# Retention scores of the first 128 keys as three products of high and low parts, behind the values' second half in every head

## The chip, the cores and the metric

The kernel runs on one core of one Trainium2 chip. The metric is the device time of one execution in microseconds; the time of a kernel is the median over its runs. A profiled execution gives a span (first to last instruction of the core) and, a little longer, its own time.

## The reference, cut to what matters

The program computes a retention layer, a latent attention layer and a hybrid layer in a row, on 256 tokens of width 1024, in float32. Only the retention layer is touched. It has four heads, each with keys and queries of 256 and values of 512 columns, and works in two chunks of 128 tokens:

```python
q = _rope(q, ROPE_BASE_A)
k = _rope(k, ROPE_BASE_A) * (DK_A ** -0.5)
...
scores = jnp.einsum('bhcd,bhed->bhce', qi, ki) * dmat
inner = jnp.einsum('bhce,bhev->bhcv', scores, vi)
```

The kernel computes the same sums without the running state: the scores of the first 128 keys with all 256 queries, and of the second 128 keys with the second 128 queries, each times a table of decays.

## The kernel before, in words

**Parts.** Most products are not plain float32. An operand is split into a high part of a shorter type (F32R) and the rest, a low part, and a product becomes three: high by high, high by low, low by high (`mm3`, lines 412 to 417). ScalarE (ACT) makes the high part by a copy, VectorE (DVE) the low part by a subtraction.

**Units.** Weights come in units of 1 MB, numbered from 0, through a ring of four slots. SyncE (SP) loads unit u when the low part of unit u-4 is made (`load`); `act_hi` makes its high part when it has landed and unit u-4 is used up; `dve_lo` makes its low part; TensorE (PE) uses it and counts `w_used`. ACT and DVE work three units ahead of PE (`AHEAD`).

**A head of the retention layer** uses six units: queries, keys, values' first and second half, gates' first and second half (u to u+5, with u = 6h for head h). On PE (`pe_retention`): queries and keys, the transposes of the head before (not in head 0), values' first half, values' second half, gates' first half, the product of scores and values ("inner", nine matmuls), gates' second half. The scores (`pe_retention_scores`, line 633) stand between the halves of the values in heads 1 to 3, and behind the second half in head 0. They are four plain float32 matmuls: two for the first keys, with 256 columns each, and two for the second keys, with 128 columns.

**Around the scores.** ACT copies queries and keys out of PSUM (`a_raw`, line 1196); POOL multiplies by the sine (line 2293), DVE by the cosine, and DVE makes the rotated `a_qk` in two instructions (lines 1697 and 1698), the second of which signals `a_rope`. PE's scores wait for `a_rope`. DVE then multiplies the scores by the decays (`a_sm`, line 1708, waits for `a_scored`), ACT makes their high part (line 1207), DVE their low part (line 1715), and PE's inner product waits for that. Every engine works its list strictly in the order written: in head 0, DVE makes the low part of unit 4 between line 1698 and line 1708 and that of unit 5 behind line 1708; in heads 1 to 3 it makes the low parts of units u+5 and u+6 between lines 1698 and 1708. ACT makes the high parts of units u+5 and u+6 one behind the other, ahead of the values' high parts (line 1205).

Of the kernel before, what the change touches and what calls it, by code (L numbers as in the profile page):

```python
# [4 lines left out]
F32 = mybir.dt.float32  # L5
F32R = mybir.dt.float32r
ACT = mybir.ActivationFunctionType
ALU = mybir.AluOpType
AX = mybir.AxisListType

P = 128
D = 1024
S = 256
# [29 lines left out]
AHEAD = 3  # L43
# [25 lines left out]

    "turned", "turned_hi", "turned_lo", "norm_turned", "norm_hi", "norm_lo", "rs_var", "rs_std",  # L70

    "a_raw", "a_sin", "a_rope", "a_scored", "a_sm", "a_sm_hi", "a_sm_lo", "a_v_hi", "a_v_lo", "a_inner", "a_o", "a_gate", "a_gated0", "a_gated1",
    "a_oturned", "a_oT_hi", "a_oT_lo",

    "o_prod", "ln_t0", "ln_t1",
# [148 lines left out]
def place_retention(k):  # L224
    k.top = k.phase
    k.a_oT = [k.place("a_oT_hi", [P, WA // P, S], F32R, at=k.phase), k.place("a_oT_lo", [P, WA // P, S], F32R)]
    k.a_raw = k.place("a_qk_raw", [P, 4, S])
    k.a_tcos = k.place("a_tcos", [P, 4, S])
    k.a_tsin = k.place("a_tsin", [P, 4, S])
    k.a_qk = k.place("a_qk", [P, 4, S])  # L230
    k.a_sm = k.place("a_scores", [P, 3 * P])
    k.a_smp = [k.place(f"a_scores_{n}", [P, 3 * P], F32R) for n in ("hi", "lo")]
    k.a_v = [k.place(f"a_v_{n}", [P, NT, DVA], F32R) for n in ("hi", "lo")]
    k.a_g = k.place("a_gate", [P, NT, DVA])
    k.a_o = k.place("a_o", [P, NT, DVA])
    k.a_st = k.place("a_stats", [P, NT, 6])
    k.a_mv = k.place("a_mv", [P, NT, 2])
    k.a_rs = k.place("a_rs", [P, NT])
    k.a_tmp = [k.place(f"a_tmp{n}", [P, NT])[:, :] for n in range(2)]
    k.a_rope = k.place("ropeA", [P, 2, S])  # L240
    k.a_decay = k.place("decay", [P, HA, 3 * P])
    k.lnw = [k.place("lnw0", [P, 2, D])]
    k.a_first = k.place("a_first", [P, KD, 3, S], at=k.at["a_oT_hi"])
    k.a_warm = k.place("a_warm", [P, 1, S], F32R, at=k.at["a_o"])
# [346 lines left out]
def pe_retention(k, h):  # L591
    T, s, ps = k.T, k.s, k.ps
    u = U_RET + 6 * h

    if h:
        T.wait_ge(s["a_raw"], 2 * h)
        T.wait_ge(s["a_sm"], h)
    if h == 0:
        pe_first_head(k)
    else:  # L600
        for half in range(2):
            feature_major(k, u + half, k.xT, KD, DKA, halves(ps[:, half, :]))
    if h:
        T.wait_ge(s["a_gated0"], h)
        T.wait_ge(s["a_gated1"], h)
        pe_turn_head(k, h - 1, (2, 3))

    if h:
        T.wait_ge(s["a_v_lo"], NT * h)
    else:  # L610
        T.wait_ge(s["x_lo"], len(PARTS))
    v_out = [ps[:, 4 + t, :] for t in range(NT)]
    token_major(k, u + 2, k.xT, 0, 4, 512, v_out, True, False)
    if h:
        pe_retention_scores(k, h)
    token_major(k, u + 3, k.xT, 4, 4, 512, v_out, False, True)
    if h == 0:
        pe_retention_scores(k, h)

    g_out = [ps[:, 2 + t, :] for t in range(NT)]  # L620
    if h:
        T.wait_ge(s["a_oT_lo"], 2 * h)
    token_major(k, u + 4, k.xT, 0, 4, 512, g_out, True, False)
    T.wait_ge(s["a_v_lo"], NT * (h + 1))
    T.wait_ge(s["a_sm_lo"], h + 1)
    for bank, block, t, first, last in ((6, 0, 0, True, True), (7, 1, 0, True, False), (7, 2, 1, False, True)):
        m = mm3(k, ps[:, bank, :], tuple(z[:, block * P:(block + 1) * P] for z in k.a_smp), tuple(z[:, t, :] for z in k.a_v),
                first, last)
    m.then_inc(s["a_inner"], 1)
    token_major(k, u + 5, k.xT, 4, 4, 512, g_out, False, True)  # L630


def pe_retention_scores(k, h):
    T, s = k.T, k.s
    T.wait_ge(s["a_rope"], h + 1)
    for e, cols in enumerate((slice(0, 2 * P), slice(2 * P, 3 * P))):
        for n in range(2):
            m = T.matmul(k.ps[:, 0, cols], k.a_qk[:, 2 + n, e * P:(e + 1) * P], k.a_qk[:, n, e * P:2 * P],  # L638
                         start=e == 0 and n == 0, stop=n == 1, skip_group_check=True)
    m.then_inc(s["a_scored"], 1)  # L640


# [543 lines left out]
def act_retention(k, h):  # L1186
    A, s, ps = k.A, k.s, k.ps
    u = U_RET + 6 * h
    act_hi(k, u + AHEAD)
    if h:  # L1190
        act_hi(k, u + 1 + AHEAD)
    A.wait_ge(s["w_used"], u + 2)
    if h:
        A.wait_ge(s["a_rope"], h)
    for n in range(2):
        A.activation(k.a_raw[:, 2 * n:2 * n + 2, :], ps[:, n, :].rearrange("p (k s) -> p k s", k=2), ACT.Copy).then_inc(s["a_raw"], 1)
    if h:
        act_turned_head(k, h - 1, (2, 3))
    else:
        act_hi(k, u + 1 + AHEAD)  # L1200
    act_hi(k, u + 2 + AHEAD)
    act_hi(k, u + 3 + AHEAD)
    A.wait_ge(s["w_used"], u + 4)
    for t in range(NT):
        A.activation(k.a_v[0][:, t, :], ps[:, 4 + t, :], ACT.Copy).then_inc(s["a_v_hi"], 1)
    A.wait_ge(s["a_sm"], h + 1)
    A.activation(k.a_smp[0][:, :], k.a_sm[:, :], ACT.Copy).then_inc(s["a_sm_hi"], 1)
    act_hi(k, u + 4 + AHEAD)
    act_hi(k, u + 5 + AHEAD)
    act_root(k, ROOT["ret"] + h, k.a_tmp)  # L1210
    A.wait_ge(s["w_used"], u + 6)
    for t in range(NT):
        m = A.activation(k.a_g[:, t, :], ps[:, 2 + t, :], ACT.Silu)
    m.then_inc(s["a_gate"], 1)


def act_turned_head(k, h, banks):
# [464 lines left out]
def dve_retention(k, h):  # L1682
    V, s, ps, own = k.V, k.s, k.ps, k.v_own
    u = U_RET + 6 * h
    cos, sin = (k.a_rope[:, n:n + 1, :].broadcast_to([P, 4, S]) for n in range(2))
    qk, tcos, tsin = k.a_qk, k.a_tcos, k.a_tsin
    dve_lo(k, u + AHEAD)
    if h:
        dve_lo(k, u + 1 + AHEAD)
        dve_turned_head(k, h - 1, (2, 3))  # L1690
    if h == 0:
        V.wait_ge(s["ropeA_in"], 16)
    V.wait_ge(s["a_raw"], 2 * h + 2)
    own.mark(V.tensor_tensor(tcos[:, :, :], k.a_raw[:, :, :], cos, ALU.mult))
    V.wait_ge(s["a_sin"], h + 1)
    own.wait()
    V.tensor_tensor(qk[:, 0::2, :], tcos[:, 0::2, :], tsin[:, 1::2, :], ALU.subtract)
    V.tensor_tensor(qk[:, 1::2, :], tcos[:, 1::2, :], tsin[:, 0::2, :], ALU.add).then_inc(s["a_rope"], 1)
    if h == 0:
        dve_lo(k, u + 1 + AHEAD)  # L1700
        V.wait_ge(s["decay_in"], 16)
    else:
        dve_lo(k, u + 2 + AHEAD)
        dve_lo(k, u + 3 + AHEAD)
    V.wait_ge(s["a_scored"], h + 1)
    if h:
        V.wait_ge(s["a_sm_lo"], h)
    V.tensor_tensor(k.a_sm[:, :], ps[:, 0, 0:3 * P], k.a_decay[:, h, :], ALU.mult).then_inc(s["a_sm"], 1)
    if h == 0:
        dve_lo(k, u + 2 + AHEAD)  # L1710
    for t in range(NT):
        V.wait_ge(s["a_v_hi"], NT * h + t + 1)
        V.tensor_tensor(k.a_v[1][:, t, :], ps[:, 4 + t, :], k.a_v[0][:, t, :].bitcast(F32), ALU.subtract).then_inc(s["a_v_lo"], 1)
    V.wait_ge(s["a_sm_hi"], h + 1)
    V.tensor_tensor(k.a_smp[1][:, :], k.a_sm[:, :], k.a_smp[0][:, :].bitcast(F32), ALU.subtract).then_inc(s["a_sm_lo"], 1)
    if h == 0:
        dve_lo(k, u + 3 + AHEAD)
    dve_lo(k, u + 4 + AHEAD)
    dve_lo(k, u + 5 + AHEAD)

    V.wait_ge(s["a_inner"], h + 1)
    for t in range(NT):
        own.mark(V.bn_stats(k.a_st[:, t, :], ps[:, 6 + t, :]))
    own.wait()
    for t in range(NT):
        own.mark(V.bn_aggr(k.a_mv[:, t, :], k.a_st[:, t, :]))
    own.wait()
    dve_root(k, ROOT["ret"] + h, k.a_mv[:, :, 1], k.a_rs[:, :], 1e-5, k.a_tmp)
    for t in range(NT):
        m = V.tensor_scalar(k.a_o[:, t, :], ps[:, 6 + t, :], k.a_mv[:, t, 0:1], k.a_rs[:, t:t + 1], ALU.subtract, ALU.mult)  # L1730
    m.then_inc(s["a_o"], 1)
    V.wait_ge(s["a_o"], h + 1)
    V.wait_ge(s["a_gate"], h + 1)
    V.tensor_tensor(k.a_o[:, 1, :], k.a_o[:, 1, :], k.a_g[:, 1, :], ALU.mult).then_inc(s["a_gated1"], 1)
# [550 lines left out]
def pool_program(k):  # L2285
    G, s = k.G, k.s
    G.wait_ge(s["ropeA_in"], 16)
    sin = k.a_rope[:, 1:2, :].broadcast_to([P, 4, S])
    for h in range(HA):
        G.wait_ge(s["a_raw"], 2 * h + 2)  # L2290
        if h:
            G.wait_ge(s["a_rope"], h)
        G.tensor_tensor(k.a_tsin[:, :, :], k.a_raw[:, :, :], sin, ALU.mult).then_inc(s["a_sin"], 1)
        G.wait_ge(s["a_gate"], h + 1)
        G.wait_ge(s["a_o"], h + 1)
        G.tensor_tensor(k.a_o[:, 0, :], k.a_o[:, 0, :], k.a_g[:, 0, :], ALU.mult).then_inc(s["a_gated0"], 1)
# [146 lines left out]
```

## Time and profile before

| | us |
|---|---|
| median of 3 runs | 870.85 (870.79 to 871.14) |
| the profiled execution, its own time | 871.64 |
| its span | 870.1 |
| PE busy | 865.6 |
| DVE busy | 604.2 |
| ACT busy | 485.5 |
| POOL busy | 101.6 |

The granted clock of TensorE has the digit 9 (90% or more) in all of the 40 slices, and its mean over the span is 1.00. In the rows below, a timeline line has the start, the time from the first start to the last end of what is merged in it, the engine, the source line, the operation, the tiles written and read, the shapes and the count; behind it, in brackets, stands idle time just before it and what ended it. Instructions of an engine overlap in their ends, so the spacing of starts is what one costs in a row of them. PEld is the load of the stationary operand, which runs beside PE. A plain float32 matmul leaves two records, so the four of a head are eight.

### The profile page before, as it was taken

What the parts mean: (1) busy time and instruction counts of PE and PEld (TensorE: products, weight loads), DVE (VectorE), ACT (ScalarE), POOL (GpSimd) and SP (SyncE); (2) the same over time, 40 slices, a digit from 0 to 9 for tenths busy, and PEclk for the clock granted to TensorE, in tenths of its full rate; (3) what the DMA queues carried; (4) which work ended last, traced back from release to release, by engine and by line L of the source; (5) the groups of instructions that cost most, each with busy time, mean ns of one, the idle gap of its engine ahead of it and who ended that gap; (6) DMA issues with size and microseconds to landing.
All of it is one profiled execution on the core that took longest, in us unless ns stands there. A gap on an engine that the chain in (4) does not pass through costs nothing.

```text
span 870.1 us, 13537 instructions
## 1 busy us (share of the span) xinstructions
PE 865.6 (99%) x5639; PEld 781.5 (90%) x5639; DVE 604.2 (69%) x885; ACT 485.5 (56%) x678; POOL 101.6 (12%) x50
## 2 busy tenths in 40 slices
PE   9999999999999999999999999999999999999998
PEld 8898898888999999999888999999999888888887
DVE  5976666559687777778578688788966676664442
ACT  6555445443656666666437667997744555553330
POOL 0110101000000000000000000225000045551000
PEclk9999999999999999999999999999999999999999
DMA  9844554653554444455564555333446555555520
GB/s 345 325 162 188 193 195 169 227 170 109 191 189 131 156 154 154 156 197 188 176 252 165 186 189 188 103 127 111 146 168 218 195 192 194 186 184 199 194 86 24
DMA packets 24829, 154.05 MB, mean 177 GB/s; under 512 B 3136, under 2 KB 3776, under 8 KB 8640
## 3 DMA queue, kind: packets, MB, share of 16 engines
q1 hardware_dynamic: 23024, 148.71, 48.3%
q10 hardware_dynamic: 1584, 3.96, 1.4%
q8 instruction: 44, 0.72, 0.3%
q0 software_dynamic: 160, 0.52, 0.1%
q14 instruction: 17, 0.14, 0.0%
HBM read 152.13 MB, written 1.05 MB: 176 GB/s over the span
## 4 chain that ended last, share of the span: by engine, by line
PE 98%; DMA 1%; SPq 0%; ACT 0%; issue 0%; DVE 0%; ACTq 0%
PE ps L415 26%; PE ps L417 26%; PE ps L416 26%; PE ps L506 6%; PE ps L509 3%; DMA a_first<-in_k_part 1%; PE ps L559 1%; PE ps L522 1%; PE ps L560 1%; PE ps L741 1%; PE ps L566 1%; PE ps L907 1%; PE ps L935 1%; PE ps L638 1%; PE ps L751 1%; PE ps L924 1%
## 5 line engine op out<-in xcount | busy, mean ns | idle before, releaser
L1596 DVE TENSOR_TENSOR w_lo_ring<-w_raw,w_hi_ring 128x2048 fp32r<-128x2048 f32 (+2 forms) x143 | 312.1, 2191 | 144.9 <-ACT w_hi_ring L1110 144.6
L1110 ACT ACTIVATE w_hi_ring<-w_raw 128x2048 fp32r<-128x2048 f32 (+2 forms) x143 | 260.2, 1827 | 110.4 <-PE ps L417 104.9
L415 PE MATMUL ps<-xT_hi,w_hi_ring 128*128 128x256 f32 x512 | 145.6, 284 | 0.0
L416 PE MATMUL ps<-xT_lo,w_hi_ring 128*128 128x256 f32 x512 | 143.4, 280 | 0.0
L417 PE MATMUL ps<-xT_hi,w_lo_ring 128*128 128x256 f32 x512 | 143.2, 280 | 0.0
L415 PEld LDWEIGHTS ps<-xT_hi,w_hi_ring 128*128 128x128 f32 x512 | 96.6, 189 | 0.8
L416 PEld LDWEIGHTS ps<-xT_lo,w_hi_ring 128*128 128x128 f32 x512 | 96.7, 189 | 0.2
L417 PEld LDWEIGHTS ps<-xT_hi,w_lo_ring 128*128 128x128 f32 x512 | 96.6, 189 | 0.0
L415 PE MATMUL ps<-w_hi_ring,xT_hi 128*128 128x512 f32 (+1 forms) x224 | 86.7, 387 | 0.0
L417 PE MATMUL ps<-w_hi_ring,xT_lo 128*128 128x512 f32 (+1 forms) x224 | 86.0, 384 | 0.0
L416 PE MATMUL ps<-w_lo_ring,xT_hi 128*128 128x512 f32 (+1 forms) x224 | 85.9, 384 | 0.0
L506 PE MATMUL ps<-xw,w_hi_ring 128*128 128x512 f32 x240 | 75.4, 395 | 0.0
L2322 POOL TENSOR_TENSOR c_fT_lo<-c_fr,c_fT_hi 128x512 fp32r<-128x512 f32 x16 | 46.0, 2875 | 131.5 <-ACT c_fT_hi L1584 131.5
L509 PEld LDWEIGHTS ps<-xw,w_lo_ring 128*128 128x128 f32 x240 | 45.1, 188 | 10.7
L416 PE MATMUL ps<-w_lo_ring,c_fT_hi 128*128 128x512 f32 (+1 forms) x130 | 50.2, 386 | 0.0
L415 PE MATMUL ps<-w_hi_ring,c_fT_hi 128*128 128x512 f32 (+1 forms) x130 | 50.2, 386 | 0.0
L417 PE MATMUL ps<-w_hi_ring,c_fT_lo 128*128 128x512 f32 (+1 forms) x130 | 50.1, 386 | 0.0
L417 PEld LDWEIGHTS ps<-w_hi_ring,xT_lo 128*128 128x128 f32 x224 | 42.0, 188 | 8.3
L415 PEld LDWEIGHTS ps<-w_hi_ring,xT_hi 128*128 128x128 f32 x224 | 42.1, 188 | 7.8
L416 PEld LDWEIGHTS ps<-w_lo_ring,xT_hi 128*128 128x128 f32 x224 | 42.1, 188 | 7.8
L509 PE MATMUL ps<-xw,w_lo_ring 128*128 128x256 f32 x240 | 47.1, 278 | 0.0
L415 PE MATMUL ps<-b_qlatT_hi,w_hi_ring 128*128 128x256 f32 x144 | 41.1, 285 | 0.0
(359 smaller groups left out, 1811.3 us busy)
## 6 DMA issues: line engine op xcount, KB each, us to landing
w_raw<-in_a_w_in SPq DMA_DIRECT2D x21, 1024.0 KB, 4.9
w_raw<-in_w_ff_in SPq DMA_DIRECT2D x16, 1024.0 KB, 4.7
w_raw<-in_w_ff_out SPq DMA_DIRECT2D x16, 1024.0 KB, 4.8
w_raw<-in_b_w_uq SPq DMA_DIRECT2D x16, 576.0 KB, 4.5
w_raw<-in_a_w_out SPq DMA_DIRECT2D x8, 1024.0 KB, 4.9
w_raw<-in_b_w_gate SPq DMA_DIRECT2D x8, 1024.0 KB, 4.8
w_raw<-in_kv_w_up SPq DMA_DIRECT2D x8, 1024.0 KB, 4.8
w_raw<-in_b_w_out SPq DMA_DIRECT2D x8, 1024.0 KB, 5.0
```

Source lines behind the costliest of these rows:

```text
L415: k.T.matmul(out, lh, rh, start=start, stop=False, skip_group_check=True)
L416: k.T.matmul(out, lh, rl, start=False, stop=False, skip_group_check=True)
L417: return k.T.matmul(out, ll, rh, start=False, stop=stop, skip_group_check=True)
L506: k.T.matmul(out, wh[:, n, c * P:(c + 1) * P], xw[:, n, :, :].rearrange("p a s -> p (a s)"), start=n == 0, stop=False, skip_group_check=True)
L509: m = k.T.matmul(out[:, 0:S], wl[:, n, c * P:(c + 1) * P], xw[:, n, 0, :], start=False, stop=n == KD - 1, skip_group_check=True)
L522: m = k.T.transpose(bank[:, (2 * n + t) * P:(2 * n + t + 1) * P], src(t, 2 * pair + n), k.ident[:, :])
L559: T.matmul(out, xh[:, n, tokens], wh[:, n, :], start=n == 0, stop=False, skip_group_check=True)
L560: T.matmul(out, xh[:, n, tokens], wl[:, n, :], start=False, stop=False, skip_group_check=True)
L566: m = T.matmul(out, xl[:, n, tokens], wh[:, n, :], start=False, stop=False, skip_group_check=True)
L1110: k.A.activation(k.hi[:, in_slot(u)], k.raw[u % RING][:, 0:size(u)], ACT.Copy).then_inc(k.s["w_hi"], 1)
L1596: k.V.tensor_tensor(k.lo[:, in_slot(u)], k.raw[u % RING][:, 0:size(u)], k.hi[:, in_slot(u)].bitcast(F32), ALU.subtract).then_inc(k.s["w_lo ...
L2322: G.tensor_tensor(k.c_fT[1][:, 2 * n:2 * n + 2, :], k.c_fr[:, n % 4, :, :], k.c_fT[0][:, 2 * n:2 * n + 2, :].bitcast(F32), ALU.subtract).t ...
```

## The change

The rotated queries (all 256 tokens) and the first 128 keys get high and low parts, `a_qkp`, kept in the memory of `a_tcos` and `a_tsin`, which are free by then. ACT makes the high parts in two copies (128x512 and 128x256) behind the high part of unit u+5, and waits for `a_rope` for them. DVE makes the low parts in two subtractions of these shapes behind the low part of unit u+5 (unit 4 in head 0) and ahead of the next one. PE's scores wait for these low parts. For the first keys they are two times three products of 256 columns; the second keys stay plain float32. In all heads the scores stand behind the values' second half. POOL's product with the sine waits also for the scores of the head before.

```diff
-    if h:
-        pe_retention_scores(k, h)
     token_major(k, u + 3, k.xT, 4, 4, 512, v_out, False, True)
-    if h == 0:
-        pe_retention_scores(k, h)
+    pe_retention_scores(k, h)
...
-    T.wait_ge(s["a_rope"], h + 1)
-    for e, cols in enumerate((slice(0, 2 * P), slice(2 * P, 3 * P))):
-        for n in range(2):
-            m = T.matmul(k.ps[:, 0, cols], k.a_qk[:, 2 + n, e * P:(e + 1) * P], k.a_qk[:, n, e * P:2 * P],
-                         start=e == 0 and n == 0, stop=n == 1, skip_group_check=True)
+    T.wait_ge(s["a_qk_lo"], h + 1)
+    for n in range(2):
+        mm3(k, k.ps[:, 0, 0:2 * P], tuple(z[:, 2 + n, 0:P] for z in k.a_qkp), tuple(z[:, n, :] for z in k.a_qkp), n == 0, n == 1)
+    for n in range(2):
+        m = T.matmul(k.ps[:, 0, 2 * P:3 * P], k.a_qk[:, 2 + n, P:2 * P], k.a_qk[:, n, P:2 * P], start=False, stop=n == 1,
+                     skip_group_check=True)
...
     act_hi(k, u + 2 + AHEAD)
+    A.wait_ge(s["a_rope"], h + 1)
+    for part in retention_parts(k.a_qkp[0], k.a_qk):
+        A.activation(*part, ACT.Copy).then_inc(s["a_qk_hi"], 1)
     act_hi(k, u + 3 + AHEAD)
...
+def retention_parts(*tiles):
+
+    return [[z[:, n:n + 2, cols] for z in tiles] for n, cols in ((0, slice(0, S)), (2, slice(0, P)))]
...
     V.tensor_tensor(qk[:, 1::2, :], tcos[:, 1::2, :], tsin[:, 0::2, :], ALU.add).then_inc(s["a_rope"], 1)
+    dve_lo(k, u + (2 if h else 1) + AHEAD)
+    for n, (out, qk, hi) in enumerate(retention_parts(k.a_qkp[1], k.a_qk, k.a_qkp[0])):
+        V.wait_ge(s["a_qk_hi"], 2 * h + n + 1)
+        m = V.tensor_tensor(out, qk, hi.bitcast(F32), ALU.subtract)
+    m.then_inc(s["a_qk_lo"], 1)
     if h == 0:
-        dve_lo(k, u + 1 + AHEAD)
         V.wait_ge(s["decay_in"], 16)
     else:
-        dve_lo(k, u + 2 + AHEAD)
         dve_lo(k, u + 3 + AHEAD)
...
             G.wait_ge(s["a_rope"], h)
+            G.wait_ge(s["a_scored"], h)
```

## Rows read from the trace of the kernel before

**Rows 1.** The page: busy time by engine; granted clock by slices; chain by engine.
```profile
PE 865.6 (99%) x5639; PEld 781.5 (90%) x5639; DVE 604.2 (69%) x885; ACT 485.5 (56%) x678; POOL 101.6 (12%) x50
...
PEclk9999999999999999999999999999999999999999
...
PE 98%; DMA 1%; SPq 0%; ACT 0%; issue 0%; DVE 0%; ACTq 0%
```

**Rows 2.** Waits of PE, whole span: who for whom, us in total, times, longest.
```profile
PE ps L578 <- DVE a_warm L1652: 1.2, 1, 1.2
PE ps L470 <- ACT w_hi_ring L1118: 0.9, 2, 0.7
```

**Rows 3.** The chain in order of time: start, us, what; scores of heads 0 and 1.
```profile
29.30 1.31 PE ps L638 x8
...
61.44 1.38 PE ps L638 x8
```

**Rows 4.** Timeline of PE in head 0: last value matmul, scores, first gate, first inner.
```profile
28.91 0.39 PE L417 MATMUL ps<-w_hi_ring,xT_lo 128*128 128x512 f32 x1
...
29.14 1.47 PE L638 MATMUL ps<-a_qk 128*128 128x256 f32 x8
...
30.37 0.48 PE L415 MATMUL ps<-w_hi_ring,xT_hi 128*128 128x512 f32 x1
...
35.94 0.39 PE L415 MATMUL ps<-a_v_hi,a_scores_hi 128*128 128x512 f32 x1
```

**Rows 5.** Timeline of PE, 30.25 to 30.26: first of the four 128-column score records.
```profile
30.00 0.50 PE L638 MATMUL ps<-a_qk 128*128 128x128 f32 x3
```

**Rows 6.** Timeline of PE: first and last of 14 successive F32R matmuls of 256 columns.
```profile
43.42 0.28 PE L415 MATMUL ps<-xT_hi,w_hi_ring 128*128 128x256 f32 x1
...
44.97 0.28 PE L416 MATMUL ps<-xT_lo,w_hi_ring 128*128 128x256 f32 x1
```

**Rows 7.** Timeline of DVE in head 0, around the scores.
```profile
26.99 0.68 DVE L1698 TENSOR_TENSOR a_qk<-a_tcos,a_tsin 128x512 f32<-128x512 f32 x1
27.59 2.28 DVE L1596 TENSOR_TENSOR w_lo_ring<-w_raw,w_hi_ring 128x2048 fp32r<-128x2048 f32 x1
...
31.19 2.28 DVE L1596 TENSOR_TENSOR w_lo_ring<-w_raw,w_hi_ring 128x2048 fp32r<-128x2048 f32 x1
33.39 1.28 DVE L1713 TENSOR_TENSOR a_v_lo<-ps,a_v_hi 128x512 fp32r<-128x512 f32 x2
34.59 0.55 DVE L1715 TENSOR_TENSOR a_scores_lo<-a_scores,a_scores_hi 128x384 fp32r<-128x384 f32 x1
```

**Rows 8.** Timeline of ACT in head 0: high parts of units 5 and 6.
```profile
26.13 1.92 ACT L1110 ACTIVATE w_hi_ring<-w_raw 128x2048 fp32r<-128x2048 f32 x1 [2.65 <-DMA w_raw<-in_a_w_in]
28.62 1.92 ACT L1110 ACTIVATE w_hi_ring<-w_raw 128x2048 fp32r<-128x2048 f32 x1 [0.57 <-DMA w_raw<-in_a_w_in]
```

**Rows 9.** Groups by line and shape, 0 to 250 us: busy us, mean ns of one.
```profile
L1604 DVE TENSOR_TENSOR w_lo_ring<-a_first,w_hi_ring 128x256 fp32r<-128x256 f32 x8 | 3.0, 419 | 0.0
...
L1118 ACT ACTIVATE w_hi_ring<-a_first 128x256 fp32r<-128x256 f32 x8 | 2.8, 401 | 0.0
...
L1125 ACT ACTIVATE w_hi_ring<-w_raw 128x512 fp32r<-128x512 f32 x4 | 2.2, 620 | 0.0
```

**Rows 10.** Timeline of PEld in head 1: the scores' first load.
```profile
61.24 1.39 PEld L638 LDWEIGHTS ps<-a_qk 128*128 128x128 f32 x8 [0.23 <-DVE a_qk L1698]
```

**Rows 11.** Timelines of DVE and ACT in head 1, around the scores.
```profile
61.11 4.68 DVE L1596 TENSOR_TENSOR w_lo_ring<-w_raw,w_hi_ring 128x2048 fp32r<-128x2048 f32 x2
...
61.53 1.93 ACT L1110 ACTIVATE w_hi_ring<-w_raw 128x2048 fp32r<-128x2048 f32 x1 [2.53 <-PE ps L417]
```

**Rows 12.** Timeline of PE at the start, 256-column matmuls.
```profile
5.75 0.62 PE L470 MATMUL ps<-xT_hi,w_hi_ring 128*128 128x256 f32 x2
...
6.17 0.44 PE L474 MATMUL ps<-xT_lo,w_hi_ring 128*128 128x256 f32 x2
...
9.11 0.47 PE L470 MATMUL ps<-xT_hi,w_hi_ring 128*128 128x256 f32 x2 [0.74 <-ACT w_hi_ring L1118]
```

More of the change, by code:

```diff
@@ L70 @@
     "turned", "turned_hi", "turned_lo", "norm_turned", "norm_hi", "norm_lo", "rs_var", "rs_std",
-    "a_raw", "a_sin", "a_rope", "a_scored", "a_sm", "a_sm_hi", "a_sm_lo", "a_v_hi", "a_v_lo", "a_inner", "a_o", "a_gate", "a_gated0", "a_gated1",
+    "a_raw", "a_sin", "a_rope", "a_qk_hi", "a_qk_lo", "a_scored", "a_sm", "a_sm_hi", "a_sm_lo", "a_v_hi", "a_v_lo", "a_inner", "a_o", "a_gate", "a_gated0", "a_gated1",
     "a_oturned", "a_oT_hi", "a_oT_lo",
@@ L230, in place_retention @@
     k.a_qk = k.place("a_qk", [P, 4, S])
+    k.a_qkp = [k.place(f"a_qk_{n}", [P, 4, S], F32R, at=k.at[t]) for n, t in (("hi", "a_tcos"), ("lo", "a_tsin"))]
     k.a_sm = k.place("a_scores", [P, 3 * P])
```

## Prediction, made before the changed kernel was run

> **What bounds the kernel now.** I read the page first: PE is busy for 865.6 of 870.1 us, and the chain that ended last runs 98% over PE [rows 1]. Then the waits of PE: there are only three, all in the first 10 us [rows 2]. So from 10 us on PE is never out of work. Two things follow. A microsecond of matmul work taken away is a microsecond gained, unless something else then comes too late; and any wait that the change puts in front of PE is paid in full, because no later wait could swallow it. The question is therefore only: how much shorter do the scores get, and are the new parts ready when PE comes to them? For the second I read the timelines of DVE and ACT around the scores, head 0 and head 1 apart, because the orders in them differ.
>
> **The scores themselves.** In head 0 the eight records of the scores start at 29.14, and the four of 128 columns at 30.00 [rows 4, 5]. So the four records of 256 columns, the ones replaced, take 0.86 us, or 0.215 each. Their replacement is six F32R matmuls of 256 columns, each with its own stationary operand. The nearest rows are those of the next queries: 14 such matmuls start between 43.42 and 44.97, 13 spacings, 0.119 each [rows 6]. Six make 0.715. The gain is 0.145 us a head, 0.58 in four heads. The ends: at half the spacing of a 512-column matmul (0.23, from 28.91 to 29.14 [rows 4]) six make 0.69 and the gain is 0.68. On the other side, the first gate matmul after the scores takes 0.48 where others take 0.39 [rows 4], a toll of 0.09 for going from plain float32 back to F32R; it stays as it is, but if the way from F32R parts to plain float32 inside the scores costs the same, the gain is 0.055 a head, 0.22 in all. I take 0.58, since 28.91 to 29.14 shows no toll on the way in.
>
> A rule gives a little more: the Trainium skill, "TensorE: Matmul & The Clock Gate", section "Back-to-back issue gap", states columns over 2.4 GHz plus 2.5 ns, that is 109 ns for 256 columns, where the trace has 119 [rows 6]; an estimate by it makes six 0.66 and the four heads' gain 0.80 instead of 0.58, the sum +0.71 instead of +0.93. I keep the trace's spacing.
>
> **The move in heads 1 to 3.** There the scores' first load waits 0.23 us for `a_rope` [rows 10], most of it hidden; what remains is that the chain gives the scores 1.38 us in head 1 (1.39 in heads 2 and 3) against 1.31 in head 0, where nothing is waited for [rows 3]. Behind the values' second half this wait is gone if the low parts are early. I follow head 1. DVE begins the low parts of units 11 and 12 at 61.11, 4.68 us for both [rows 11]; `a_rope` comes 0.08 after that, as in head 0, where line 1698 ends at 27.67 and the next begins at 27.59 [rows 7], so at 61.19. In the new order: low part of unit 11 to 63.4; then the two subtractions, 0.60 us for 128x512 (the spacing from 26.99 to 27.59 [rows 7]) and 0.42 for 128x256 [rows 9], so `a_qk_lo` comes at about 64.4. ACT's two copies, 0.62 and 0.40 [rows 9], start at 61.2 and end at 62.2, before DVE asks for them. PE begins the values' second half where the scores stood, at 61.3, and needs some 5.5 us for its 24 matmuls (30.37 to 35.94 for the gates' first half [rows 4]). It comes to the scores at about 66.8: 2.4 us to spare. The gain is 0.07 in each of three heads, 0.21; the ends are nothing and the whole 0.23 each, 0.69.
>
> What is pushed back there: on ACT, the high part of unit 12 stands behind the new wait and copies and starts at 62.2 instead of 61.53 [rows 11]; on DVE, the low part of unit 12 ends at 66.7 instead of 65.8, and with it SP's load of unit 16 is issued 0.9 us later. PE needs unit 12 only in the next head, over 10 us on, and ACT's high parts in these heads wait for PE, not for a DMA [rows 11], so this costs nothing. The decays, until now done under the values' second half, come behind it: scores over at 67.9, then, by what they take in head 0, `a_sm` and its high part, each of the shape of `a_sm_lo` and taken at its 0.55, two low parts of values 1.2, `a_sm_lo` 0.55 [rows 7], so ready by 70.8 with all of it in a row; PE's inner product begins after the gates' first half, at about 73.4. Some 2.6 us of cover. POOL's added wait is for the scores of the head before, over 20 us past when it asks: nothing.
>
> **Head 0, where the time is lost.** Here the scores already stood behind the values, and PE came to them at 29.14 with `a_rope` done at 27.67 [rows 4, 7]. Now it waits for `a_qk_lo`. DVE goes on from line 1698 to the low part of unit 4 at 27.59, as before, and its next instruction can start 2.20 us later (31.19 to 33.39 [rows 7]), at 29.79. The first subtraction takes 0.60, the second 0.42: `a_qk_lo` at 30.81. ACT is not later: its high part of unit 5 runs from 26.13 to 28.05 [rows 8], the copies to 28.65 and 29.05, ahead of 29.79 and 30.39. A load that waits starts about 0.05 after its releaser (61.24 [rows 10] after 61.19). PE starts at 30.86 instead of 29.14: **a stall of 1.72 us**. Its ends: 1.65, if the second subtraction costs its spacing and not its whole 0.42, and 2.2, if both copies and both subtractions run a tenth slower and the restart costs the 0.09 toll once more.
>
> What is queued behind in head 0: on ACT, the high part of unit 6 starts at 29.05 instead of 28.62, 0.4 us later; on DVE, `a_sm` waits for scores that end some 1.6 us later than now, and behind it come the low part of unit 5, the values' low parts and `a_sm_lo`. Now that last one ends at 35.14 and PE asks for it at 35.94 [rows 4, 7]. Both move by about 1.6, so the 0.8 us of cover stays and nothing more is late. SP's load of unit 9 waits for unit 5's low part and goes out 1.6 later, with more than 10 us until PE comes to it, later by the same.
>
> **Sum.** -0.58 - 0.21 + 1.72 = +0.93 us. Against the profiled execution's own 871.64 (span 870.1) that is 872.6; that execution is 0.8 above the median of the runs, so for the median: 870.85 + 0.93 = 871.8. A measurement of this kernel can tell about 0.2%, 1.74 us, from no change: the forecast is no change. With the ends of the terms, the forecast's own range is -0.68 - 0.69 + 1.65 = +0.3 to -0.22 + 2.2 = +2.0; likely 871.2 to 872.6.
>
> **Rivals.**
>
> *The stall costs the clock (slower).* The granted clock has the highest digit in all slices [rows 1], its upper level of 2.4 GHz; still, at the start two 256-column matmuls take 0.42 (5.75 to 6.17), half the later rate, and from about 6.2 on they run at the full rate [rows 12]. So some 5 us after PE's first work at 1.2 [rows 2] ran as at 1.2 GHz. If the stall sent PE back there for as long, that costs half of 5 us: 870.85 + 0.93 + 2.5 = 874.3. For it: no gap in this trace, after the start, is as long. Against it: after an idle time of 0.74 us at 8.37 matmuls went on at full rate [rows 12]. It comes about if this stall does what those 0.74 us did not. Chance 0.07. The Trainium skill, "TensorE: Matmul & The Clock Gate", section "HAM oscillation — how this bites in real kernels", says that waits of PE for data send its clock back to half and the next matmuls start slowly; no run shown here has a stall that did so.
>
> *Unit 5 lands late (slower).* ACT's copies stand behind the high part of unit 5, which waits for a DMA at 26.13 [rows 8]. A landing over 1.15 us later moves the copies past 29.79 and each further microsecond is added to the stall; 2 us late gives 872.7. Today PE needs unit 5 only after the inner product, past 38 us, so the steady times say nothing on how this landing scatters. Chance 0.09.
>
> *The three products are not cheaper.* If each of the six costs 0.143 and not 0.119, the first gain is zero and the time is 870.85 - 0.21 + 1.72 = 872.4. Against it: 0.119 held in 14 successive ones [rows 6]. Chance 0.05.
>
> *No stall.* If PE got the parts by 29.14, the gains alone would stand: 870.85 - 0.79 = 870.1. That needs DVE 1.7 us earlier, while its low part of unit 4 alone takes 2.2. Chance 0.03.
>
> **How the numbers follow.** The forecast has 0.76. Some 0.07 of it lies over 872.6, and so do the clock with its 0.07 and about half of the late landing, 0.04: slower by over 0.2% has 0.18. Faster by over 0.2% would need a gain of 1.74, more than both gains at their upper ends without the stall (1.37): 0.02. Within 0.2%: 0.80. The range takes in the forecast, the third rival and most of the late landing: 870.5 to 873.3; the clock and the case of no stall stay outside.
>
> **What the changed profile would show.** PE's load of the scores in head 0 idle for about 1.8 us on DVE's second subtraction, and no other PE wait after 10 us; the scores' first 256-column matmuls 0.12 apart; in heads 1 to 3 no idle time before the scores; the inner product never waiting. I am wrong if PE waits in heads 1 to 3, at any inner product, or if matmuls of 256 columns behind the stall are 0.21 apart.

## The result, and the profile after

The changed kernel takes 872.1 us in the median of 22 runs, the kernel before 871.06 beside it: 1.04 us more, a ratio of 1.0014 with a 95% interval of 1.0008 to 1.002. That is under the forecast's bound of 0.2% and so counts as no change; the interval leaves out zero, though, so the loss is real, and its sign and size are those of the forecast of +0.93.

PE's waits, whole span of the changed kernel (who for whom, us in total, times, longest), beside [rows 2]:

```profile
PE ps L416 <- DVE a_qk_lo L1709: 1.6, 1, 1.6
PE ps L579 <- DVE a_warm L1659: 1.2, 1, 1.2
```

One wait is new, it comes once, and it is for the second of the two new subtractions. Where it stands shows in the timeline of PE in head 0, last value matmul to first gate matmul, and the inner product, beside [rows 4]:

```profile
28.06 0.39 PE L418 MATMUL ps<-w_hi_ring,xT_lo 128*128 128x512 f32 x1
30.02 0.39 PE L416 MATMUL ps<-a_qk_hi 128*128 128x256 f32 x1 [1.57 <-DVE a_qk_lo L1709]
30.25 0.28 PE L417 MATMUL ps<-a_qk_lo,a_qk_hi 128*128 128x256 f32 x1
30.36 0.28 PE L418 MATMUL ps<-a_qk_hi,a_qk_lo 128*128 128x256 f32 x1
...
30.84 0.61 PE L637 MATMUL ps<-a_qk 128*128 128x128 f32 x4
31.20 0.47 PE L416 MATMUL ps<-w_hi_ring,xT_hi 128*128 128x512 f32 x1
...
36.77 0.39 PE L416 MATMUL ps<-a_v_hi,a_scores_hi 128*128 128x512 f32 x1
```

In this execution everything up to the values runs 0.85 us earlier than in the profiled execution of before (28.06 against 28.91 in [rows 4]), because some of the first inputs landed earlier (ACT starts on the fifth part of them at 10.26 against 11.11, and the 0.9 us that PE waited for ACT in [rows 2] is absent); only distances can be compared. That is also why the two profiled executions, 871.64 and 871.65 us, look alike. From the last value matmul of head 0 to the end of the span, which leaves the start out, it is 841.19 us before (870.1 less 28.91) and 842.24 after (870.3 less 28.06): +1.05, to 0.1 us, as the spans are given. After the value matmul at 28.06 the next would start at 28.29, 0.23 later. The first score matmul starts at 30.02: a stall of 1.73 us. From the last value matmul to the first gate matmul it is now 3.14 us, before it was 1.46 [rows 4]: head 0 loses 1.68.

The two engines behind it, DVE and ACT in head 0, beside [rows 7, 8]:

```profile
26.73 2.29 DVE L1603 TENSOR_TENSOR w_lo_ring<-w_raw,w_hi_ring 128x2048 fp32r<-128x2048 f32 x1
28.94 1.03 DVE L1709 TENSOR_TENSOR a_qk_lo<-a_qk,a_qk_hi 128x512 fp32r<-128x512 f32 x2
31.55 0.56 DVE L1718 TENSOR_TENSOR a_scores<-ps,decay 128x384 f32<-128x384 f32 x1 [1.58 <-PE ps L637]
...
35.42 0.55 DVE L1725 TENSOR_TENSOR a_scores_lo<-a_scores,a_scores_hi 128x384 fp32r<-128x384 f32 x1
```
```profile
26.47 1.92 ACT L1109 ACTIVATE w_hi_ring<-w_raw 128x2048 fp32r<-128x2048 f32 x1 [3.93 <-DMA w_raw<-in_a_w_in]
28.30 0.92 ACT L1203 ACTIVATE a_qk_hi<-a_qk 128x512 fp32r<-128x512 f32 x2
```

DVE goes from line 1705 over the low part of unit 4 to the subtractions without a gap, and PE starts 0.05 after they end at 29.97. The low part of the scores ends at 35.97, and the inner product starts at 36.77, without a wait: 0.8 us of cover, as before.

And in heads 1 to 3, PE around the scores of head 1, first before, then after:

```profile
61.27 1.54 PE L638 MATMUL ps<-a_qk 128*128 128x256 f32 x8
62.58 0.47 PE L415 MATMUL ps<-w_hi_ring,xT_hi 128*128 128x512 f32 x1
```
```profile
67.31 0.39 PE L418 MATMUL ps<-w_hi_ring,xT_lo 128*128 128x512 f32 x1
67.54 0.28 PE L416 MATMUL ps<-a_qk_hi 128*128 128x256 f32 x1
67.65 0.28 PE L417 MATMUL ps<-a_qk_lo,a_qk_hi 128*128 128x256 f32 x1
...
68.25 0.61 PE L637 MATMUL ps<-a_qk 128*128 128x128 f32 x4
68.62 0.47 PE L416 MATMUL ps<-w_hi_ring,xT_hi 128*128 128x512 f32 x1
```

No wait; the six products take 0.71 us, all scores 1.08 by starts (67.54 to 68.62). Before, they took 1.31 by starts (61.27 to 62.58), so the gain is 0.23; the forecast had 0.215 a head. Three times 0.23 against 1.68 gives +0.99.

### The profile page after: what moved, and what is told of

Its sections match the earlier page's. It is cut to its first block, busy times and chain, and to the rows that moved or that the text cites. A ratio compares the mean times of both kernels' runs of the same rounds, so it can differ in the third digit from the quotient of the medians.

```text
span 870.3 us, 13569 instructions
## 1 busy us (share of the span) xinstructions
PE 865.2 (99%) x5647; PEld 781.8 (90%) x5647; DVE 607.7 (70%) x893; ACT 488.9 (56%) x686; POOL 101.5 (12%) x50
## 3 DMA queue, kind: packets, MB, share of 16 engines
HBM read 152.13 MB, written 1.05 MB: 176 GB/s over the span
## 4 chain that ended last, share of the span: by engine, by line
PE 96%; DMA 1%; DVE 1%; SPq 1%; issue 0%; ACT 0%; DVEq 0%
PE ps L416 26%; PE ps L418 25%; PE ps L417 25%; PE ps L507 6%; PE ps L510 3%; DMA w_raw<-in_a_w_in 1%; PE ps L560 1%; PE ps L523 1%; PE ps L567 1%; PE ps L561 1%; PE ps L740 1%; PE ps L906 1%; PE ps L934 1%; PE ps L923 1%; PE ps L750 1%; PE ps L495 0%
```

## The experiments

**Undo it in head 0 alone.** Head 0 keeps plain scores and gets no parts:

```diff
 def pe_retention_scores(k, h):
...
-    T.wait_ge(s["a_qk_lo"], h + 1)
+    if h == 0:
+        T.wait_ge(s["a_rope"], h + 1)
+        for e, cols in enumerate((slice(0, 2 * P), slice(2 * P, 3 * P))):
+            for n in range(2):
+                m = T.matmul(k.ps[:, 0, cols], k.a_qk[:, 2 + n, e * P:(e + 1) * P], k.a_qk[:, n, e * P:2 * P],
+                             start=e == 0 and n == 0, stop=n == 1, skip_group_check=True)
+        m.then_inc(s["a_scored"], 1)
+        return
+    T.wait_ge(s["a_qk_lo"], h)
...
-    A.wait_ge(s["a_rope"], h + 1)
+    if h:
+        A.wait_ge(s["a_rope"], h + 1)
...
-    for n, (out, qk, hi) in enumerate(retention_parts(k.a_qkp[1], k.a_qk, k.a_qkp[0])):
-        V.wait_ge(s["a_qk_hi"], 2 * h + n + 1)
...
+    if h:
+        for n, (out, qk, hi) in enumerate(retention_parts(k.a_qkp[1], k.a_qk, k.a_qkp[0])):
+            V.wait_ge(s["a_qk_hi"], 2 * h + n - 1)
...
```

> Head 0 keeps the four plain float32 score matmuls and waits for the rotation alone; heads 1 to 3 are as in the changed kernel. My theory (the loss is the stall in head 0, the gains in heads 1 to 3 are 0.22 us each): the stall of 1.7 us is gone, no wait of PE after 10 us, time 0.66 us below the kernel before (ratio 0.9992), 1.7 us below the changed kernel. Rival (the stall is made good by later slack, and the loss is spread over all heads by the added work of ACT and DVE): at most 0.4 us below the changed kernel.

Measured: 870.25 us against 871.23, ratio 0.9989 (0.998 to 0.9998); PE waits once, for its first operand:

```profile
PE ps L579 <- DVE a_warm L1668: 1.2, 1, 1.2
```

By medians 0.98 below the kernel before, where 0.66 was expected; the interval, 0.2 to 1.7 us, holds both. From the last value matmul of head 0 (27.86) to the end of the span (868.4) it is 840.54 us, 0.65 less than before, as expected. By medians it is some 2 us (0.98 and 1.04) below the changed kernel, which rules out a loss spread over the heads. This version is faster than both kernels, over the kernel before by an amount near the limit of what can be measured.

**The move alone.** The four plain matmuls in all heads, behind the values, and no parts:

```diff
-    T.wait_ge(s["a_qk_lo"], h + 1)
+    T.wait_ge(s["a_rope"], h + 1)
...
-    for n in range(2):
-        mm3(k, k.ps[:, 0, 0:2 * P], tuple(z[:, 2 + n, 0:P] for z in k.a_qkp), tuple(z[:, n, :] for z in k.a_qkp), n == 0, n == 1)
...
-    A.wait_ge(s["a_rope"], h + 1)
-    for part in retention_parts(k.a_qkp[0], k.a_qk):
-        A.activation(*part, ACT.Copy).then_inc(s["a_qk_hi"], 1)
...
-        m = V.tensor_tensor(out, qk, hi.bitcast(F32), ALU.subtract)
-    m.then_inc(s["a_qk_lo"], 1)
```

> The scores stay plain float32 in all heads and wait for the rotation alone; only their place is that of the changed kernel, behind the values' second half. Theory: in heads 1 to 3 the wait of the score's first load is gone and the scores cost 1.31 us in each by the chain, as in head 0, against 1.38: 0.2 us below the kernel before; the three products then are worth 0.15 us more in each of these heads. Rival (all of the 0.23 us that heads 1 to 3 gain is the wait, the products gain nothing): scores cost 1.15 to 1.2 us here.

Measured: 870.98 us against 871.23, ratio 0.9999 (0.9991 to 1.0008): too little to be told by the times. From the last value matmul of head 0 (27.98) to the end of the span (869.0) it is 841.02 us, 0.17 less than before, where 0.2 was expected, and the trace shows where. PE in head 1 (the eight records of the scores, then the first gate matmul), and the chain's scores in heads 1 to 3:

```profile
65.78 1.47 PE L636 MATMUL ps<-a_qk 128*128 128x256 f32 x8
67.00 0.48 PE L416 MATMUL ps<-w_hi_ring,xT_hi 128*128 128x512 f32 x1
```
```profile
65.94 1.31 PE ps L636 x8
...
103.51 1.31 PE ps L636 x8
...
141.08 1.31 PE ps L636 x8
```

1.31 in each, as in head 0 of the kernel before; the 0.07 of the wait is gone, and nothing else. By starts the plain scores take 1.22 here and the three-product ones 1.08 in the changed kernel: the products are worth 0.14 us a head, the move 0.07 to 0.09.

**Is it ACT or DVE that is late in head 0?** Only ACT's order is changed, the copies ahead of the high part of unit 5:

```diff
-    act_hi(k, u + 2 + AHEAD)
+    if h:
+        act_hi(k, u + 2 + AHEAD)
     A.wait_ge(s["a_rope"], h + 1)
     for part in retention_parts(k.a_qkp[0], k.a_qk):
         A.activation(*part, ACT.Copy).then_inc(s["a_qk_hi"], 1)
+    if h == 0:
+        act_hi(k, u + 2 + AHEAD)
```

> As the changed kernel, but in head 0 ACT makes the two high parts of queries and keys ahead of the high part of unit 5, so that they don't stand behind its landing. Theory (DVE's low part of unit 4 and its two subtractions set the stall): the stall stays within 0.1 us of 1.73 us and the time is that of the changed kernel, 0.9 to 1.0 us above the kernel before. Rival (the landing of unit 5 sets it in many executions): the time falls by 0.3 us or more, and times above 873 don't appear.

Measured: 872.26 us, ratio 1.001 (1.0001 to 1.0019). The copies now start at 27.82, right behind the rotation, and the scores are no earlier for it:

```profile
27.82 0.94 ACT L1204 ACTIVATE a_qk_hi<-a_qk 128x512 fp32r<-128x512 f32 x2 [3.68 <-DVE a_qk L1708]
```
```profile
29.02 0.39 PE L418 MATMUL ps<-w_hi_ring,xT_lo 128*128 128x512 f32 x1
30.98 0.39 PE L416 MATMUL ps<-a_qk_hi 128*128 128x256 f32 x1 [1.57 <-DVE a_qk_lo L1712]
```

30.98 less 29.25 is 1.73 again, and by medians the loss is 1.03 us, as in the changed kernel. So DVE's queue sets the stall, and the landing of unit 5 does not in most executions. The rival's other sign did come: no time is above 873 (highest 872.63 of 11). In the changed kernel 2 of 22 are, so that can be chance.

**The parts first on DVE too.** In addition, in head 0, the two subtractions ahead of the low part of unit 4:

```diff
-    dve_lo(k, u + (2 if h else 1) + AHEAD)
+    if h:
+        dve_lo(k, u + 2 + AHEAD)
     for n, (out, qk, hi) in enumerate(retention_parts(k.a_qkp[1], k.a_qk, k.a_qkp[0])):
...
     m.then_inc(s["a_qk_lo"], 1)
+    if h == 0:
+        dve_lo(k, u + 1 + AHEAD)
```

> As the one before, and in head 0 DVE also makes the two low parts ahead of the low part of unit 4. Theory: the wait in front of the scores falls from 1.73 to about 0.3 us, but the low part of unit 4 comes 1.5 us later, at about 31.5 in the time of the kernel before, and PE waits about 1.1 us for it in front of the gates' first half: together 1.4 us, time 0.6 us above the kernel before. Rival (the low part of unit 4 has slack of its own): the second wait is absent and the time is 0.4 us below the kernel before.

Measured: 871.9 us, 0.67 above the kernel before; ratio 1.0007 (0.9999 to 1.0016). PE in head 0:

```profile
28.00 0.39 PE L418 MATMUL ps<-w_hi_ring,xT_lo 128*128 128x512 f32 x1
28.57 0.39 PE L416 MATMUL ps<-a_qk_hi 128*128 128x256 f32 x1 [0.18 <-DVE a_qk_lo L1713]
...
29.39 0.61 PE L637 MATMUL ps<-a_qk 128*128 128x128 f32 x4
30.77 0.50 PE L416 MATMUL ps<-w_hi_ring,xT_hi 128*128 128x512 f32 x1 [0.77 <-DVE w_lo_ring L1606]
```

The wait before the scores falls to 0.34 (28.57 less 28.23), and one of 1.01 appears before the gates (1.38 from 29.39, where 0.37 is usual): 1.35 together, as expected. The low part of unit 4 had no slack to give. Until then the scores themselves had covered it: it ends at 29.87 [rows 7], and the gates start at 30.37 [rows 4].

**Why the scores had to move in heads 1 to 3.** Three products, but in the old place between the values' halves:

```diff
+    if h:
+        pe_retention_scores(k, h)
     token_major(k, u + 3, k.xT, 4, 4, 512, v_out, False, True)
-    pe_retention_scores(k, h)
+    if h == 0:
+        pe_retention_scores(k, h)
```

> As the changed kernel, but in heads 1 to 3 the scores, as three products, stand between the two halves of the values, where the plain ones stood. Theory: PE waits there for DVE's second subtraction in each of these heads, from about 61.3 to 64.5 in head 1, 3.1 us, and the three products give back 0.15: with head 0's loss of 1.7, 10.5 us above the kernel before, ratio 1.012. Matmuls of 256 columns behind each stall are 0.12 us apart. Rival (a stall costs the clock as well): they are 0.21 apart for some microseconds, and the time is above that by 2.5 us for each stall of this kind, 18 us above the kernel before.

Measured: 888.31 us, ratio 1.0186 (1.0152 to 1.022), 17 us above the kernel before and not the 10.5 of my theory; the rival had 18. The four executions spread from 884.47 us, with a mean granted clock of 0.996, to 890.6, with 0.990. The stalls are there, 3.52, 3.10 and 3.11 us, but they aren't all. PE in head 1, and two stretches of it (us; busy time of PE, PEld, DVE, ACT and POOL; granted clock, DMA share, GB/s):

```profile
62.84 0.39 PE L418 MATMUL ps<-w_hi_ring,xT_lo 128*128 128x512 f32 x1
66.59 0.58 PE L416 MATMUL ps<-a_qk_hi 128*128 128x256 f32 x1 [3.36 <-DVE a_qk_lo L1712]
66.97 0.41 PE L417 MATMUL ps<-a_qk_lo,a_qk_hi 128*128 128x256 f32 x1
67.18 0.41 PE L418 MATMUL ps<-a_qk_hi,a_qk_lo 128*128 128x256 f32 x1
```
```profile
66.60:69.00 2.40, 2.40 (x11) 2.40 (x12) 2.14 (x1) 0.00 (x0) 0.00 (x0) 0.50 1.03 317
...
73.00:76.00 3.00, 3.00 (x15) 2.45 (x14) 0.00 (x0) 0.00 (x0) 0.00 (x0) 1.00 0.00 0
```

The granted clock is 0.50, that is 1.2 GHz, and matmuls of 256 columns are 0.21 us apart. It lasts from 66.6 to about 72.7 in head 1, 110.1 to 113.7 in head 2 and 152.2 to 158.0 in head 3, where the spacing returns to its old value; half of these times, 7.8 us, is lost. With the three stalls (9.7) and head 0 (1.7), less the products' 0.4, that is 18.8, and this execution took 889.74, 18.7 above the 871.09 of before. So the rival that I had given 0.07 for head 0 is real for longer stalls.

**How near is head 0's stall to that?** One further subtraction of 128x512 on DVE, between the low part of unit 4 and the new ones, then two:

```diff
+    if h == 0:
+        V.wait_ge(s["a_rope"], 1)
+        for i in range(1):
+            V.tensor_tensor(k.a_oT[1][:, 8 + 2 * i:10 + 2 * i, :], k.a_qk[:, 0:2, :], k.a_qk[:, 2:4, :], ALU.subtract)
```

> As the changed kernel, with one further subtraction of 128x512 on DVE in head 0, into memory that nothing has filled yet, between the low part of unit 4 and the two subtractions that PE waits for. Theory (head 0 loses what DVE is late by, and the clock is untouched by a stall of this length): the stall grows from 1.73 by 0.6 to 2.3 us and the time is 0.6 us above the changed kernel, 1.6 above the kernel before. Rival (the clock falls here too, as behind the stalls of 2.95 to 3.4 us): matmuls of 256 columns 0.21 us apart behind the stall, granted clock 0.5, and 3.5 to 4.5 us above the kernel before.

> As the one before, with two such subtractions. Stall 2.9 us. If the clock stays: 1.2 us above the changed kernel, 2.2 above the kernel before. If it falls as it did behind the stalls of 2.95 us between the halves of the values: 1.8 to 3.0 us more, 4.0 to 5.2 above the kernel before, or a spread between these two from one execution to the next.

Measured with one: 873.72 us, ratio 1.0027 (1.0017 to 1.0038). Here the single executions matter. In two of seven the mean granted clock over the span is 1.000 and they took 872.34 and 872.78; in five it is 0.998 and they took 873.37 to 874.10. The first group lies 1.6 us above the kernel before, as for an untouched clock; the second 1.2 more. PE in the profiled execution, one of the second group, and a stretch behind the stall:

```profile
28.07 0.39 PE L418 MATMUL ps<-w_hi_ring,xT_lo 128*128 128x512 f32 x1
30.63 0.58 PE L416 MATMUL ps<-a_qk_hi 128*128 128x256 f32 x1 [2.17 <-DVE a_qk_lo L1713]
31.01 0.41 PE L417 MATMUL ps<-a_qk_lo,a_qk_hi 128*128 128x256 f32 x1
31.23 0.41 PE L418 MATMUL ps<-a_qk_hi,a_qk_lo 128*128 128x256 f32 x1
```
```profile
31.00:32.00 1.00, 1.00 (x6) 1.00 (x6) 0.00 (x0) 0.36 (x1) 0.00 (x0) 0.50 1.01 426
```

With two: 874.22 us, ratio 1.0035 (1.0021 to 1.0048); two of five executions have 1.000 (872.6 and 873.42), three 0.998 (874.22 to 875.42). In the profiled one, the clock falls only when PE has been at work again for 1.4 us (from 31.00 to 32.40, as 0.6 us at half speed make the 0.70 below), behind a stall of 2.96:

```profile
27.81 0.39 PE L418 MATMUL ps<-w_hi_ring,xT_lo 128*128 128x512 f32 x1
31.00 0.39 PE L416 MATMUL ps<-a_qk_hi 128*128 128x256 f32 x1 [2.80 <-DVE a_qk_lo L1713]
```
```profile
31.00:32.00 1.00, 1.00 (x8) 1.00 (x9) 0.00 (x0) 0.00 (x0) 0.00 (x0) 1.00 1.01 426
32.00:33.00 1.00, 1.00 (x7) 0.81 (x7) 0.47 (x2) 0.00 (x0) 0.00 (x0) 0.70 0.83 352
33.00:34.00 1.00, 1.00 (x4) 0.81 (x3) 1.00 (x2) 0.88 (x2) 0.00 (x0) 0.50 0.01 0
```

So the clock seems not to fall by the length of the stall alone: the same kernel has it in some executions and not in others, and by their times the others had the stall too, though only one execution of each kernel has a trace. The changed kernel has it as well: of its 22 executions, 20 have a mean granted clock of 1.000 (871.62 to 872.56 us) and two have 0.998, 873.43 and 875.51, its two slowest. None of the 60 executions of the kernel before that ran beside the experiments has less than 1.000, nor has any of the 44 of the first four experiments.

**The late landing, forced.** The load of the tokens for the residual, 1 MB, moved ahead of unit 5's load:

```diff
                 k.SP.dma_start(k.ident[:, :], d["k_ident"]).then_inc(s["ident_in"], 16)
+                k.SP.dma_start(k.res[:, :, :], d["x"][0].rearrange("(t p) n -> p t n", p=P)).then_inc(s["res_x"], 16)
...
-    k.SP.dma_start(k.res[:, :, :], d["x"][0].rearrange("(t p) n -> p t n", p=P)).then_inc(s["res_x"], 16)
```

> As the changed kernel, but the load of the tokens for the residual (1 MB) is issued in head 0 just ahead of unit 5's load and not after the last head, so that unit 5 lands some 2.6 us later (1 MB at the 400 GB/s that the DMA moves then). Theory (my rival of the late landing, forced): ACT's high part of unit 5 ends near 30.7 in the time of the kernel before, its two copies near 31.6, DVE's second subtraction near 32.1; the stall is set by the landing and is about 3.0 us in place of 1.73; time 1.3 us above the changed kernel with an untouched clock, 2.5 to 3.5 us above it in executions in which the clock falls (mean granted clock 0.998 in place of 1.000). Rival (the landing has more cover than I count): stall and time as in the changed kernel.

Measured: 875.27 us, ratio 1.0051 (1.0037 to 1.0064): 4.5 above the kernel before, 3.4 above what the changed kernel is. Four of five executions have 0.998; the one with 1.000 took 873.96, 3.2 above the kernel before. ACT and DVE in head 0:

```profile
28.77 1.91 ACT L1109 ACTIVATE w_hi_ring<-w_raw 128x2048 fp32r<-128x2048 f32 x1 [5.84 <-DMA w_raw<-in_a_w_in]
30.59 0.92 ACT L1203 ACTIVATE a_qk_hi<-a_qk 128x512 fp32r<-128x512 f32 x2
```
```profile
31.23 1.03 DVE L1709 TENSOR_TENSOR a_qk_lo<-a_qk,a_qk_hi 128x512 fp32r<-128x512 f32 x2 [1.82 <-ACT a_qk_hi L1203]
```

PE, and a stretch behind the stall:

```profile
28.45 0.39 PE L418 MATMUL ps<-w_hi_ring,xT_lo 128*128 128x512 f32 x1
32.32 0.58 PE L416 MATMUL ps<-a_qk_hi 128*128 128x256 f32 x1 [3.48 <-DVE a_qk_lo L1709]
```
```profile
33.00:34.00 1.00, 1.00 (x7) 1.00 (x7) 0.00 (x0) 1.00 (x3) 0.00 (x0) 0.50 0.83 344
```

DVE now idles 1.82 us for ACT's copies, and the stall is 3.64 us (PE's scores start at 32.32, due at 28.68) instead of the 3.0 that I expected from a landing 2.6 later. Against PE's stream the landing was later than that: before, ACT began on unit 5 2.78 us ahead of the last value matmul (26.13 and 28.91 [rows 8, 4]), here 0.32 behind it (28.77 and 28.45), 3.10 in all. Less the forecast's cover of 1.15 that adds 1.95 to 1.72: 3.67. The mechanism is as my rival had it: beyond the cover, each microsecond of landing is one of stall.

## Why the prediction was right, point by point

**The stall in head 0** was forecast at 1.72 us and is 1.73. Each link of it stood in the rows of before: the start of DVE's low part of unit 4, the 2.20 of it, 0.60 and 0.42 for the subtractions [rows 7, 9], 0.05 to PE. One sign was off: the load of the first operand idles 2.00 us there, not about 1.8. Changing ACT's order left it at 1.73; changing DVE's took 1.39 of it away and put 1.01 elsewhere; plain scores in head 0 removed it.

**The three products** were forecast 0.145 us cheaper a head. In heads 1 to 3 it is 0.14. In head 0 this term was mis-sized: 0.82 (30.02 to 30.84) against 0.86, a gain of 0.04. The spacing from the first to the second is 0.23 there and not 0.12. PEld shows the difference: in head 0 the load of the first stationary operand starts together with its matmul at 30.02, in head 1 it starts 0.22 ahead of it, at 67.32:

```profile
30.02 0.19 PEld L416 LDWEIGHTS ps<-a_qk_hi 128*128 128x128 f32 x1 [2.00 <-DVE a_qk_lo L1709]
...
67.32 0.19 PEld L416 LDWEIGHTS ps<-a_qk_hi 128*128 128x128 f32 x1
```

The rows that I took the spacing from stood in an unbroken stream. That made the forecast 0.1 us too low; heads 1 to 3, each 0.02 better than forecast, gave about half of it back. That the sum lies 0.11 from the medians is in part luck, as their interval is 0.7 to 1.7 us.

**The waits in heads 1 to 3** were forecast at 0.07 a head; by the chain of the move alone it is that (0.09 by starts). The parts were ready as counted: in head 1, where PE comes to the scores at 67.54, DVE's second subtraction ended at 65.57 (64.54 and 1.03 for both), 2.0 us earlier (2.4 forecast). Nothing behind them was late.

**The clock** was given 0.07 as a rival, with the price of 2.5 us. The clock fell in 2 of 22 executions of the changed kernel, and where a trace shows it, in the longer stalls, it costs half of 2.8 to 6.1 us, so 1.4 to 3.0. What I had against it, that 0.74 us of idleness did no harm [rows 12], was a weak argument: 1.73 us mostly does none, and 2.3 does in five of seven. The Trainium skill, "TensorE: Matmul & The Clock Gate", section "HAM oscillation — how this bites in real kernels", says that waits for data send PE back to half its clock; the trace of the kernel with three stalls agrees, with its 0.50. Not every such wait did so here: behind the 1.73 us in the trace of the changed kernel the granted clock is 1.00.

**The late landing** was given 0.09 and a cover of 1.15 us (by the 0.62 of [rows 9] the first copy ends at 28.67, not at the 28.65 that I wrote, and the cover is 1.12). In the profiled execution after, that cover had shrunk to about nothing: ACT's first copy starts at 28.30 and, at the 0.62 of [rows 9], ends at 28.92, and DVE began to use it at 28.94. ACT began on unit 5 1.59 us ahead of the last value matmul there (26.47 and 28.06), where it was 2.78 before. So the landing does scatter by about a microsecond against PE's stream. Whether the two longest executions had a late landing, a clock that fell behind the ordinary stall, or both, stays open: they have no trace. For the longest the clock alone is too little: the lowest mean that rounds to 0.998, 0.9975, stands for 2.2 us lost of 875, and 875.51 is 2.95 above the slowest execution with 1.000. Something else was late in it too, and a late landing would be that; it is not shown. With ACT's copies ahead of unit 5 none of 11 executions had a fallen clock; as only 2 in 22 have one otherwise, that proves nothing.

**That the loss was not made good later** follows from PE: no wait after head 0 in which it could have been absorbed, before and after.

## What to carry to other kernels

A cheaper form of an operation has to be paid for by whoever prepares its operands. Where the engines work ahead (heads 1 to 3) that was free; in the first stage, where VectorE was only 1.5 us ahead of PE, 1 us of preparation behind a 2.2 us job cost 1.7 us, seven times what the cheaper form and its new place gave back in a later head (0.23), so change the steady stages and leave the first one as it is. When a stall of TensorE is weighed, weigh the clock behind it as well: here 1.7 us mostly cost only itself, stalls of 2.3 to 3.6 us mostly cost 1.2 to 3 us more.

## What the hardware showed that I had not expected

In every trace with a stall of TensorE of 2.3 us or more, a granted clock of 0.50 follows. The mean granted clock was below 1.000 in five of seven executions of the kernel with a stall of 2.3 us in its trace, in three of five with 2.96, in four of five with 3.64, and in all four of the kernel with three stalls of 3.1 to 3.5 us; in the changed kernel, whose trace has a stall of 1.73 us and no fall, in two of 22. So one kernel can have it in one execution and not in the next. The clock fell during the stall or, in one trace, 1.4 us after work had begun again, and came back after 2.8 us of work (behind the stall of 3.64) to 6.1 us. Beside that: after a wait, the first of several matmuls of 256 columns at full clock costs 0.22 or 0.23 us until the next, and not 0.12, in four traces.
